# The even mixer's sample step placed between the token tiles of half one's out-projection

### What does this kernel compute?

```python
def _s5(u, s0, ...):                      # even mixer, channel half A
    ...
    bu = jnp.einsum('gpc,btgc->btgp', b_bar, ug)
    if s0 is not None:
        bu = bu.at[:, 0].add(lam_bar[None] * s0)      # the sample tokens: one step from a given state
    _, s = lax.associative_scan(_scan_combine, (a, bu), axis=1)
    y = jnp.real(jnp.einsum('gcp,btgp->btgc', c_mat, s)).reshape(bn, t, D_A) + d_skip.astype(f32) * uf
    g = jax.nn.gelu(y)
    out = g * jax.nn.sigmoid(g @ glu_w.astype(f32) + glu_b.astype(f32))
    return out.astype(u.dtype), s[:, t - 1]

# _even_mixer: out = jnp.concatenate([y_a, y_b], axis=-1) @ w_out
# layer 0: even mixer, LN(ALPHA*x + f(x)), ConvFFN, LN; layer 1: Conformer module, LN, ConvFFN, LN
```

### What was edited?

The sample step is taken out of steps 12 to 14 and cut into pieces. TensorE runs them ahead of out-projection tiles 1, 2, 3, 5 and 7, ScalarE ahead of its row work of tiles 1, 3 and 6 with the sigmoids after the last tile, VectorE ahead of tiles 2 and 4 with the last product after the last tile. Three PSUM banks leave the ring at tile 1 and come back at tile 7. The sample's tiles in SBUF lie elsewhere. Half two's result is stored in two parts: the 1024 prompt columns without waiting for the sample step, the 16 sample columns after it, and the store of the new sample state moves behind the other transfers.

```diff
+    def pe_sample(pe, i):
+        if i == 1:
+            for key, freed in ((("us",), ("us", (0,))), (("s0", 0), ("sns0", (1,))), (("s0", 1), ("tq", (2,)))):
+                _, was = R.take(key, freed, keep=True)
+                if was:
+                    pe.wait_ge(*S[was[0]][was[1]])
+            bk = bank(("us",))
...
+            ins.then_inc(*S.usm(0))
...
+                    ins = pe.transpose(bk[:, q * 128:(q + 1) * 128], S0R[:, q, 64 * w:64 * w + 128], ident)
+                ins.then_inc(*S.s0t(w))
+        elif i == 2:
+            pe.wait_ge(*S.us[0])
+            pe.wait_ge(*S.s0b[0])
+            s0v = S0B.rearrange("p (s g) -> p s g", g=32)
+            bk = take_bank_at(pe, R.of.get(("us",), 0), ("yss",), "ye_s", (0,))
+            for g in range(32):
+                yo = bk[:NS, g * 16:(g + 1) * 16]
+                pe.matmul(yo, US[:, g * NS:(g + 1) * NS], TOEP[0:16, g, 0:16], start=True, stop=False)
+                ins = pe.matmul(yo, s0v[:, :, g], CM1[:, g, 0:16], start=False, stop=True)
+            ins.then_inc(*S.yss(0))
+        elif i == 3:
...
+                ins = pe.matmul(bk[:, g * NS:(g + 1) * NS], BM7[:, g, :], US[:, g * NS:(g + 1) * NS], start=True,
+                                stop=True)
+            ins.then_inc(*S.xss(0))
+        elif i == 5:
+            pe.wait_ge(*S.sns[0])
...
+            pe.wait_ge(*S.ye_s[0])
...
+            ins.then_inc(*S.yts(0))
+        elif i == 7:
...
+            pe.wait_ge(*S.gbf_s[0])
...
+            ins.then_inc(*S.zms(0))
+            for key in (("zs",), ("snt",), ("yts",)):
+                R.put_back(key)
...
         elif s == 12:
             pe_yt(pe, 1, 0)
-            pe_sample_state(pe)
-        elif s == 13:
-            pe_sample_y(pe)
         elif s == 14:
             pe_yt(pe, 1, 1)
-            pe_sample_glu(pe)
...
-        pe_project(pe, st, "mix", 0, wide_half(pe, st, 0, ("outab", st), XB if st else YM, wait_ym))
+        pe_project(pe, st, "mix", 0, wide_half(pe, st, 0, ("outab", st), XB if st else YM, wait_ym),
+                   (lambda i: None) if st else lambda i: pe_sample(pe, i))
...
+    def act_sample(act, i):
+        if i == 1:
+            act.wait_ge(*S.ya[1, 1, 3])
+            act.wait_ge(*S.usm[0])
+            act.copy(US, bank(("us",))[:16, :]).then_inc(*S.us(0))
+            act.wait_ge(*S.s0t[0])
+            act.copy(S0B, bank(("s0", 0))).then_inc(*S.s0b(0))
+        elif i == 3:
...
+        elif i == 6:
+            act.wait_ge(*S.sntm[0])
+            act.copy(SNT, r4(bank(("snt",)))).then_inc(*S.snt(0))
+            act.wait_ge(*S.yts[0])
...
+            act.copy(GABS, G32S).then_inc(*S.gbf_s(0))
...
     def dve_out_ab(dve, st):
+        def sample(i):
+            if st == 0 and i == 2:
+                dve_sample_decay(dve)
+            if st == 0 and i == 4:
+                dve_sample_state(dve)
...
         if st == 0:
-            dve.wait_ge(*S.sn_out[1])
...
+            dve_sample_glu(dve)
...
         sp.wait_ge(*S.ya[1, 1, 3])
-        sp.wait_ge(*S.ya_s[3])
-        sp.dma_start(out=YMD[:, 0:4, :], in_=YA1).then_inc(*S.ym_out.dma(2))
+        sp.dma_start(out=YMD[:, 0:4, 0:1024], in_=YA1[:, :, 0:1024]).then_inc(*S.ym_out.dma(2))
```

More of the change, by code:

```diff
@@ L461, in build_program @@
     BM7 = view(U_W, [16, 32, 128], BF16)
-    K_ = Region(SAMPLE_W)
+    K_ = Region(SIG_W + 1024)
     GSS = K_.take([128, 4, NS])
-    US = K_.take([16, 512], BF16)
+    US = view(SIG_W, [16, 512], BF16)
     S0B = K_.take([128, 512], BF16)
@@ L468, in build_program @@
     SIGS = K_.take([128, 4, NS])
-    assert K_.w <= SAMPLE_W + 1024
+    assert K_.w <= SIG_W + 1536
     K_ = Region(UT_W)
@@ L474, in build_program @@
     assert K_.w <= SIG_W
-    SNT = view(UT_W, [128, 4, 128])
+    SNT = view(STG_W + 2048, [128, 4, 128])
     F_ = Region(STAGE)
@@ L1598, in sp_even @@
         sp.dma_start(out=BM7, in_=BM[112:128, :, :]).then_inc(*S.bm7_in.dma(0))
[L1599 to L1603, removed]
         sp.wait_ge(*S.fs2[1])
@@ L1618, in sp_even @@
         sp.dma_start(out=convst, in_=D["convst"]).then_inc(*S.convst_in.dma(0))
+        sp.wait_ge(*S.snt[0])
+        sp.dma_start(out=D["sars"].rearrange("s (g n) -> (s g) n", n=64).rearrange("(q p) n -> p q n", p=128),
+                     in_=SNT[:, :, 0:64]).then_inc(*S.sn_out.dma(0))
+        sp.dma_start(out=D["sais"].rearrange("s (g n) -> (s g) n", n=64).rearrange("(q p) n -> p q n", p=128),
+                     in_=SNT[:, :, 64:128]).then_inc(*S.sn_out.dma(1))
+        sp.wait_ge(*S.ym_out[2])
+        sp.wait_ge(*S.ya_s[3])
+        sp.dma_start(out=YMD[:, 0:4, 1024:NCOL], in_=YA1[:, :, 1024:NCOL]).then_inc(*S.ym_out.dma(3))
         sp.wait_ge(*S.sbv_out[0])
-        sp.wait_ge(*S.ym_out[2])
+        sp.wait_ge(*S.ym_out[3])
         sp.wait_ge(*S.ymb_out[0])
@@ L1806, in pe_gtok @@
         ins.then_inc(*S.gtok_tr(0))
[L1808 to L1816, removed]
-            for q in range(4):
[L1818 to L1855, removed]
+    def pe_sample(pe, i):
[6 more added lines that the diff above has]
+            for g in range(32):
+                ins = pe.matmul(bk[:16, g * NS:(g + 1) * NS], AS[:, g * 16:(g + 1) * 16], identb[:NS, :NS], start=True,
+                                stop=True)
+            ins.then_inc(*S.usm(0))
+            for w in range(2):
+                bk = bank(("s0", w))
+                pe.wait_ge(*S.s0_in[2])
+                for q in range(4):
+                    ins = pe.transpose(bk[:, q * 128:(q + 1) * 128], S0R[:, q, 64 * w:64 * w + 128], ident)
[5 more added lines that the diff above has]
+            bk = take_bank_at(pe, R.of.get(("us",), 0), ("yss",), "ye_s", (0,))
+            for g in range(32):
+                yo = bk[:NS, g * 16:(g + 1) * 16]
[3 more added lines that the diff above has]
+        elif i == 3:
+            pe.wait_ge(*S.bm7_in[0])
+            bk = take_bank_at(pe, R.of.get(("s0", 0), 0), ("xss",), "sns", (0,))
+            for g in range(32):
+                ins = pe.matmul(bk[:, g * NS:(g + 1) * NS], BM7[:, g, :], US[:, g * NS:(g + 1) * NS], start=True,
+                                stop=True)
+            ins.then_inc(*S.xss(0))
+        elif i == 5:
+            pe.wait_ge(*S.sns[0])
+            bk = take_bank_at(pe, R.of.get(("s0", 1), 0), ("snt",), "snt", (0,))
+            for q in range(4):
+                ins = pe.transpose(bk[:, q * 128:(q + 1) * 128], SNS[:, q * 128:(q + 1) * 128], ident)
+            ins.then_inc(*S.sntm(0))
+            bk = take_bank_at(pe, R.of.get(("yss",), 0), ("yts",), "gl_s", (0,))
+            pe.wait_ge(*S.ye_s[0])
+            for m in range(4):
+                ins = pe.transpose(bk[:, m * NS:(m + 1) * NS], Y32S[:, m * 128:(m + 1) * 128], ident[:NS, :NS])
+            ins.then_inc(*S.yts(0))
+        elif i == 7:
+            bk = take_bank_at(pe, R.of.get(("xss",), 0), ("zs",), "sg_s", (0,))
+            glv = GLW.rearrange("p (k n) -> p k n", k=4)
+            pe.wait_ge(*S.gbf_s[0])
+            for m in range(4):
+                for k in range(4):
+                    ins = pe.matmul(bk[:, m * NS:(m + 1) * NS], glv[:, k, m * 128:(m + 1) * 128], GABS[:, k, :],
+                                    start=k == 0, stop=k == 3)
+            ins.then_inc(*S.zms(0))
+            for key in (("zs",), ("snt",), ("yts",)):
+                R.put_back(key)
@@ L2061, in act_setup_k, with act_sample_end @@
                 act.copy(sl4(KALL, 4 * b + i), r4(bank(("km", b)))[32 * i:32 * i + 16]).then_inc(*S.kall(b, i))
[L2063 to L2085, removed]
+    def act_sample(act, i):
[6 more added lines that the diff above has]
+        elif i == 3:
+            act.wait_ge(*S.yss[0])
+            act.copy(Y32S, bank(("yss",))[:NS, :]).then_inc(*S.ye_s(0))
+        elif i == 6:
+            act.wait_ge(*S.sntm[0])
+            act.copy(SNT, r4(bank(("snt",)))).then_inc(*S.snt(0))
+            act.wait_ge(*S.yts[0])
+            act.activation(G32S, bank(("yts",))[:, 0:4 * NS].rearrange("p (a b) -> p a b", a=4), AF.Gelu_apprx_tanh
+                           ).then_inc(*S.gl_s(0))
+            act.wait_ge(*S.gl_s[0])
+            act.copy(GABS, G32S).then_inc(*S.gbf_s(0))
+    def act_sample_end(act):
+            act.wait_ge(*S.zms[0])
+            for m in range(4):
+                ins = act.activation(SIGS[:, m, :], bank(("zs",))[:, m * NS:(m + 1) * NS], AF.Sigmoid,
+                                     bias=colP(PC["glub"] + m))
+            ins.then_inc(*S.sg_s(0))
     def act_fill(act, s):
@@ L2116, in act_fill @@
             act_gl(act, 1, 0)
-            act_sample_state(act)
-        elif s == 13:
-            act_sample_y(act)
         elif s == 14:
             act_gl(act, 1, 1)
-            act_sample_glu(act)
         elif s == 15:
@@ L2153, in spread @@
                 act.wait_ge(*S.ym_out[2])
+            if st == 0:
+                act_sample(act, i)
         act_project(act, st, "mix", 0, spread)
+        if st == 0:
+            act_sample_end(act)
```

(12 more changed lines are left out.)

### Where does the old version spend its time?

How to read it: one execution, slowest core, us unless ns; L and a number is a source line. 1 busy time by engine, 2 the same in 40 slices (tenths; PEclk the granted TensorE clock), 3 DMA queues, 4 the chain that set the end, 5 groups by cost and what they waited for, 6 DMA issues and landing times.

```text
span 1734.1 us, 30598 instructions; the slowest of 8 cores (1719.0 to 1734.1 us)
## 1 busy us (share of the span) xinstructions
PE 1542.3 (89%) x9341; PEld 811.1 (47%) x9341; DVE 982.5 (57%) x1760; ACT 832.8 (48%) x2052; POOL 273.8 (16%) x597
## 2 busy tenths in 40 slices
PE   4869787899999976889999879999997968999996
PEld 2535454444444432334444446665455423666542
DVE  7846784756543324856653666774333468677533
ACT  3565245755533325755541266664342367666411
POOL 1300011400012100410002440001210014000022
PEclk9979866999999998999999989999999899999998
DMA  9430136365720484076662446669227721667351
GB/s 161 69 62 1 31 46 164 75 124 110 129 42 1 96 190 88 1 134 133 109 150 85 140 87 112 111 123 50 9 70 164 155 85 29 127 118 133 2 58 50
DMA packets 57703, 157.09 MB, mean 91 GB/s; under 512 B 23355, under 2 KB 23611, under 8 KB 47977
## 3 DMA queue, kind: packets, MB, share of 16 engines
q0 software_dynamic: 17888, 93.89, 31.6%
q1 hardware_dynamic: 39657, 61.26, 16.5%
HBM read 231.43 MB, written 18.07 MB: 144 GB/s over the span
## 4 chain that ended last, share of the span: by engine, by line
PE 69%; DVE 9%; DMA 9%; issue 5%; ACT 4%; POOL 2%; SPq 1%; DVEq 0%; POOLq 0%; ACTq 0%
PE bank L1004 19%; PE bank L978 17%; PE bank L983 17%; DMA arena<-gsd 3%; DMA gsd<-arena 3%; PE bank L917 3%; DMA arena<-w_gu 2%; PE bank L1213 2%; PE bank L1187 2%; PE bank L1192 2%; DVE arena L2169 1%; PE bank L1707 1%; DVE arena L829 1%; PE bank L1657 1%; PE bank L759 1%
## 5 line engine op out<-in xcount | busy, mean ns | idle before, releaser
L978 PE MATMUL bank<-arena 128*128 128x512 bf16 (+2 forms) x1760 | 347.8, 341 | 20.8 <-DMA arena<-w_gu 18.6
L983 PE MATMUL bank<-arena 128*128 128x512 bf16 (+2 forms) x1760 | 347.5, 341 | 0.0
L1004 PE MATMUL bank<-arena 128*128 128x512 bf16 (+1 forms) x1496 | 326.6, 379 | 1.8 <-issue 1.8
L1083 DVE SCALAR_TENSOR_TENSOR arena<-arena 128x512 f32<-128x512 f32 (+2 forms) x220 | 141.7, 644 | 205.4 <-ACT arena L1046 204.1
L978 PEld LDWEIGHTS bank<-arena 128*128 128x128 bf16 x1760 | 171.9, 98 | 156.8 <-issue 25.5
L983 PEld LDWEIGHTS bank<-arena 128*128 128x128 bf16 x1760 | 173.6, 99 | 138.6 <-issue 6.2
L1041 ACT COPY arena<-bank 128x512 f32<-128x512 f32 (+2 forms) x220 | 110.5, 502 | 243.3 <-PE bank L978 233.3
L1004 PEld LDWEIGHTS bank<-arena 128*128 128x128 bf16 (+1 forms) x1496 | 145.1, 97 | 175.6 <-issue 2.9
L797 DVE SCALAR_TENSOR_TENSOR arena<-arena,bank 128x512 f32<-128x512 f32 (+1 forms) x136 | 91.3, 684 | 216.5 <-PE bank L1004 200.7
L782 ACT ACTIVATE bank<-arena 128x512 f32<-128x512 f32 (+1 forms) x136 | 81.4, 599 | 222.8 <-DVE arena L797 220.3
L1046 ACT ACTIVATE arena<-bank,arena 128x512 f32<-128x512 f32 (+2 forms) x220 | 155.1, 705 | 0.0
(11 more groups left out here) (254 smaller groups left out, 1772.4 us busy)
## 6 DMA issues: line engine op xcount, KB each, us to landing
arena<-w_gu POOLq DMA_DIRECT2D x44, 1024.0 KB, 9.4
arena<-w_dn POOLq DMA_DIRECT2D x44, 512.0 KB, 12.0
arena<-gsd SPq DMA_DIRECT2D x48, 263.0 KB, 9.4
arena<-lngb SPq DMA_DIRECT2D x8, 1024.0 KB, 6.0
arena<-xp SPq DMA_DIRECT2D x16, 512.0 KB, 6.1
arena<-w_inc POOLq DMA_DIRECT2D x8, 1024.0 KB, 11.0
yp<-arena SPq DMA_DIRECT2D x16, 512.0 KB, 3.4
gsd<-arena SPq DMA_DIRECT2D x16, 263.5 KB, 10.1
```

Of the source, the lines that this page charges most:

```text
L978: ins = pe.matmul(gb[:, :n], sv[:, k, j * 128:(j + 1) * 128], XB[:, k, c0:c0 + n], start=k == 0, stop=k == 7)
L983: ins = pe.matmul(ub[:, :n], sv[:, k, 256 + j * 128:256 + (j + 1) * 128], XB[:, k, c0:c0 + n], start=k == 0, stop=k == 7)
L1004: ins = pe.matmul(bk, HID[:, k, c:c + n], WDN[:, k, h * 512:(h + 1) * 512], start=k == 0, stop=k == NH - 1)
L1083: dve.scalar_tensor_tensor(aa[:, :p], g[:, 1:1 + p], colP(fcw + NH + hj), aa[:, :p], ALU.mult, ALU.add).then_inc(*S.tap1(st, l, r))
```

### What were the times without the change?

| what | value |
|---|---|
| time, median of 3 runs | 1741.88 us (1736.85 to 1742.31) |
| profiled execution: its own time, span of its slowest core | 1735.6 us, 1734.1 us |
| busy share of the span: PE, DVE, ACT, POOL | 89%, 57%, 48%, 16% |
| chain that ended last: PE, DVE, DMA, ACT | 69%, 9%, 9%, 4% |
| 262 to 276 us (S5 steps 14 and 15): PE, DVE, ACT busy, granted clock | 9.17, 8.39, 9.96 us of 14, 0.50 |
| 276 to 294 us (end of S5, GLU): PE, DVE, ACT busy, granted clock | 14.32, 5.35, 11.50 us of 18, 0.66 |
| 294 to 328 us (out-projection, half one): PE, DVE, ACT busy, granted clock | 30.98, 26.31, 20.46 us of 34, 1.00 |
| 340 to 400 us (FFN, half one): PE busy, granted clock | 58.91 us of 60, 0.98 |

### Faster or slower?

Change in run time: +0.54%.

The changed kernel takes 1747.97 us (median of 10 runs) against 1739.36 us for the kernel before (10 runs beside them). The ratio is 1.0054, with a 95% interval of 1.0041 to 1.0067: slower by 0.54%, 9.4 us of 1739 (the two medians differ by 8.6 us). One of the ten runs of the changed kernel, 1944.25 us at a lower granted clock on all cores, was a slow one and is left out of the ratio. The profiled execution took 1743.6 us; its slowest core, core 5, spans 1742.0 us.

The account below looks back on a forecast made before the run. The prediction took VectorE to set the S5 tail's pace and TensorE to bound the out-projection and FFN. It summed 12 - 9.5 = 2.5 to 3 us gained and forecast 1738.5 us, between 1733 and 1744.

Parts of the forecast that it names:

- a gain of 2.5 to 3 us: Whole kernel: 12 us off the out-projection's start less 9.5 us coming back, passed on by the FFN.
- The gain of the tail: Half one's S5 tail: 14.2 us of sample work and waits on VectorE go, 12 us off the out-projection's start.
- The return of 9.5 us: Out-projection: sample work comes back as 8 us on TensorE plus 1 to 2 us for delayed row statistics.
- 8 us of TensorE work: Out-projection: all sample pieces at full clock, estimated at 8 us, all in TensorE's way.
- 1 to 2 us for ScalarE's delay: Out-projection tile 6: ScalarE's copies and table load delay row statistics and the second FFN weight load, 1 to 2 us.
- its strongest way to a loss: Out-projection: small products lower the clock and five banks stall it; 14 us come back, kernel near 1744 us.
- the delay of a weight load: Into the FFN: second weight load, issued behind tile 6's row statistics, comes later; 1 to 2 us added.
- five banks would stall the out-projection: Out-projection: sample step holds three of eight PSUM banks until the last tile; part of the 14 us case.
- The other side: Out-projection: lower clock and five-bank stalls return 14 us instead of 9.5, kernel near 1744 us.

### Why was the prediction wrong?

The prediction was 1738.5 us, between 1733 and 1744, with a gain of 2.5 to 3 us as the likeliest case and a chance of 0.15 for slower by over 0.3%. (Its 1738.5 lies 3.4 us under the 1741.88 us it started from, a little more than that gain.) The kernel took 1747.97 us, 0.54% (0.41% to 0.67%) more than before.

**The main cause.** The out-projection's end is set by TensorE, and the FFN's start by TensorE and ScalarE together, so what the sample step costs there comes back in full: 22.5 us from the out-projection's first product to the FFN's ninth group of products (53.9 us before, 76.4 us after, means of eight cores), against 14.0 us by which the out-projection starts sooner. With the whole sample step left out the same stretch took 54.9 us and the kernel 0.9935 of before, so 21.5 of the added 22.5 us are the sample's own pieces; new store order and new tile addresses are not the cause.

**The gain of the tail: right in kind, 2 us too small.** The prediction added up 14.2 us of sample work and waits of VectorE in the S5 tail and took 12 us of it off the start of the out-projection, as ordinary waits would fill the rest. They didn't: the tail's last four jobs take 18.6 us instead of 32.5 on every core, 13.9 us less, and the out-projection starts 14.0 us sooner in the mean of all cores. (That it is just 12.0 us between the slowest cores of the two profiles is chance.) VectorE's waits for the small products and for the sigmoids went as described.

**The return of 9.5 us: this is the step that failed.** The prediction let 9.5 us come back in the out-projection, built from 8 us of TensorE work and 1 to 2 us for ScalarE's delay; 22.5 us came back. Both terms were too small (the pieces alone fill 11.4 us of TensorE on the slowest core), and the lower clock stood in no term.

- *The 64 small products.* They took 7.5 us in the tail at a granted clock of 0.50. The prediction wrote that down as a time at half the clock, and its 8 us at full clock for all pieces leave room for about half of it. They took 7.3 us at the new place too, with half of the block at a granted clock of 1.00. The price is that of the order: products with 16 and with 128 contraction rows alternated, 115 ns each. Where the products are of one kind, 32 of them with their own start and stop flags take 30 ns each and 16 of them adding by fours into one output 36 ns each, so neither the flags nor the adding is the price. With the same products in two passes of one kind each the block took about 2 us, at full clock and at a granted clock of 0.50 alike, and the kernel 1.0006 of before instead of 1.0054. "TensorEngine Tiling (Array Packing)", section Tiling Modes, of the Trainium skill says that going from one tiling mode to another drains the array, which fits the two orders; no trace here shows the drain itself, nor that the two kinds run in different modes.
- *The lower clock.* The granted clock fell from 1.00 to 0.50 in the out-projection at two places, inside the small products and in the wait ahead of tile 7. Tile 2 took 5.34 us and tile 7 6.21 us instead of 3.62 us: 4.3 us on the slowest core, which the prediction named only as its strongest way to a loss and not in its sum. At tile 2 it wasn't the length of the block: behind 2 us of small products the tile still took 5.31 us. Behind the wait at the FFN's start two groups of products took 3.57 and 2.61 us instead of 1.89 each; the kernel before had such a pair too, 2.42 and 3.09 us, behind a wait of 2.88 us for a weight load.
- *The gate of the sample step on ScalarE.* Its gelu needs a table load of 1.28 us ahead of ScalarE's row work of tile 6, and TensorE waited 2.46 us for it ahead of tile 7. Its sigmoids need a second one and end at 339.6 us, behind all of the out-projection's row work, which is when the FFN's first evacuations could begin. TensorE waited 5.74 us for them, because its second group of FFN products drew the PSUM bank that they read. The prediction saw only the delay of a weight load, and in the changed kernel that load no longer bound. Without the sigmoids alone the time from the FFN's first group to its ninth fell from 24.3 to 17.1 us; without the whole gate the stretch from the out-projection's first product to that ninth group fell by 11.8 us. The page "ScalarE: Activation LUTs", section What ACT_TABLE_LOAD costs, of the Trainium skill gives about 1283 ns for a load; the trace agrees with 1.28 us.
- *Banks.* The prediction feared that five banks would stall the out-projection. No such stall shows: apart from the 2.46 us for ScalarE's cast, TensorE's waits between the tiles stay at 0.2 to 0.5 us each, all for ScalarE's row work. A bank that came back into the ring before its sigmoids were made did carry the wait of 5.74 us at the FFN's start. With that bank held back the kernel still took 1.0048 of before, and TensorE waited 4.14 us five groups later, for banks that ScalarE and VectorE emptied late. So giving the bank back later is no cure. How the price divides between ScalarE's time and the bank isn't shown: of the 5.74 us only the last 2.1 us are the load and the sigmoids, the rest is row work that ScalarE does ahead of them, and no run kept the sigmoids with a bank of their own or ahead of that row work.

**The sum as it should have been.** By the traces 6.5 us for the alternation, 11.8 us for the gate (6.5 of it the sigmoids), and about 6 us for all other pieces (the stretch took 61.0 us with neither alternation nor gate, 54.9 us with no sample step). These add to 24 us where the pieces cost 21.5 us: taken out together, alternation and gate gave 15.4 us and not 18.3. In that run the stretch spread over 8 us between the cores; on two of them ScalarE's first copies waited for a store of half two's result and TensorE 2.8 us for the copies. The times bear the order of size out: the changed kernel lies at 1.0054, without the alternation at 1.0006, without the alternation and the gate at 0.9951, without the step at 0.9935. Without the gate alone the kernel was timed at 1.0017 with an interval of 0.9984 to 1.0049, and without the sigmoids alone at 1.0032 (1.0012 to 1.0051); both intervals overlap that of the changed kernel, so the gate's share is shown by the traces and not by these times.

**The other side, as the prediction put it.** It named a lower clock and bank stalls, with 14 us coming back and 1744 us. The lower clock came, with 4.3 us in the out-projection; the stalls did not; and 14 us was again too small, as the price of the alternation and of the sigmoids was in neither case.

**What stays open.** Why the clock falls after even a short block of small products wasn't tried by itself, nor how the price at the FFN's start divides between ScalarE and the bank. The kernel before with the two passes gained 8 us, and its tail explains 5.5 of them; the interval (0.66% to 0.27%) holds both numbers.

### What carries over to other kernels?

Work that waits in a latency-bound stage is not free to move into a throughput-bound one: price it there by what it makes the busiest engine do, wait for, and run at a lower clock, and price ScalarE's table loads as delays of the next stage's first evacuation. Before a slow block is moved, look at why it is slow. Here the order of 64 small products cost 5 us, and swapping it in the kernel before, with nothing moved, gave 0.9953 of its time, more than the move had been hoped to give.

### What did the runs show of the hardware that was not expected?

- Small products (16 columns) that alternate between 16 and 128 contraction rows cost 115 to 117 ns each at a granted clock of 1.00 and of 0.50 (2.4 and 1.2 GHz) alike; of one kind in a row they cost 30 to 35 ns each, at both clocks.
- The granted clock fell from 1.00 to 0.50 (a mean of 0.55 over the stretch) while TensorE was busy all the time by the profile (3.70 of 3.70 us), but with small products only. The large products behind it ran at 0.67 in the mean for 5.3 us and were back at 1.00 after.
